# Hybrid attention, SSD and mLSTM layer in float32: the attention probabilities of heads 0 to 3 turned in one group, the scores of heads 4 to 7 one group later

## The chip, the cores and the metric

The kernel runs on one core of one Trainium2 chip. The metric is the device time of one execution in microseconds (us), the median of several runs. Times inside an execution are us from the first instruction of the profile.

The engines go by the profile's names: PE is TensorE (matrix products), PEld its weight loads, ACT is ScalarE, DVE is VectorE, POOL is GpSimd, SP is SyncE, which here issues the loads from memory. Each engine works through its own list of instructions in order, and waits at an instruction until the semaphores named there have reached their counts.

## The reference

One layer on 256 rows of 1024 float32 values. An input projection (1024 to 6168 columns, in 12 groups of 512 and a few small ones) feeds three mixers; their outputs are concatenated (2048), projected by `w_out`, added to `x`, and a gated feed-forward layer with a short convolution follows. The change is in the attention mixer. With 256 rows and blocks of 256 keys there is a single block, and no other block can be routed to, so that attention is a causal softmax over 8 heads of 64:

```
aq, ak = rmsnorm(aq, q_norm_w), rmsnorm(ak, k_norm_w)      # per head
s = q @ k.T * 64 ** -0.5
p = softmax(where(key <= query, s, -1e30))
y_att = p @ v                                              # 8 heads x 64 = 512
mix = concat([y_att, y_ssm, y_mlstm]);  x = x + mix @ w_out
x = x + conv_glu(rmsnorm(x, norm2_w), w_up, conv_w, conv_b, w_down)
```

## The kernel before

**Units.** All weights come in units of 128 x 2048 float32 (1 MB), numbered u = 0, 1, 2, ...: 0 to 23 are the input projection (two for each of the 12 groups), 24 to 31 the output projection, then the feed-forward layer. SP loads a unit into one of three raw slots as soon as the unit three before it is no longer needed there. ACT copies it to a rounded half `whi` (`split`, L456), DVE subtracts to get the rest `wlo` (`split`, L922; a few units go to POOL, none of those spoken of here), and PE forms each product as high x high + high x low + low x high. For units 20 to 23 (the gate z of the SSD mixer) `pairs` (L1533) does that with 32 products each, those of 512 columns at L1543 and L1546 and those of 256 at L1544; units 24 and on go through `rows_times_pair` (L1549; L1502 to L1504).

**Order.** Nothing is scheduled by a program: three tables, written out by hand with `at(u, job)`, say which small jobs each engine does around which unit. PE does unit u and then its jobs of u. ACT and DVE do, for each u, the jobs entered with `first_at(u, ...)`, then `split(u + 2)`, then those entered with `at(u, ...)`. So the split of unit 24 stands in slot 22 of ACT and DVE.

**Attention jobs, in the order in which a head h passes them.** PE `s_out(h)` (L1745): scores, 2 products of 64 x 128. DVE `p_mask(h)` (L1134; 4 operations, L1142 to L1145): scores plus mask, two maxima, their negatives; signal `p_masked`. ACT `p_exp(h)` (L622): two exponentials with their sums. DVE `p_scale(h)` (L1147): reciprocal and two multiplications; signal `p_scaled`. PE `pT_out(h)` (L1758): three 128 x 128 blocks turned, L1565. ACT `pT_copy(h)` (L629): copied to `pT`; signal `pT_copied`. PE `o_out(h)` (L1773): probabilities times v. For each pair r of heads ACT `att_hi(r)` (L635) and DVE `att_lo(r)` (L1154) split the result for the output projection. `pT` has four places. The four banks of the tiles `mx` hold in turn the scores, the turned probabilities and the outputs: scores of heads 4, 5, 6, 7 lie in banks 0, 1, 2, 3, turned heads 0, 1, 2, 3 in banks 2, 3, 0, 1, outputs of head pairs in banks 3 and 2. That is why `o_out(0)` waits for `p_masked` of all eight heads.

**Other jobs in the same slots.** The mLSTM rows: DVE `m_rows`, `m_ssq`, `m_gate` and ACT `m_norm` (squares, a table load, a root), then PE `ml_turn` (L1784, 8 blocks turned) and the splits `transposed_hi` (ACT, L476) and `transposed_lo` (DVE, L941). The gate: after each of units 20 to 23 ACT `z_low(i)` (L615) and DVE `z_sum(i)` (L1163) add the two halves; PE waits for `z_sum` before it writes into the same half of `pj` again (units 22 and 23, and unit 24, which also waits for `att_lo(0)` before its first product).

Of the kernel before, what the change touches and what calls it, by code (L numbers as in the profile page):

```python
# [34 lines left out]

def build(nc, A, out):
    _, T, D = A["x"].shape
    NT = T // P
    KD = D // P
    AW, DH = D // 2, 64  # L40
    AH = AW // DH
# [11 lines left out]
    assert (T, D, SH, AH, MH) == (256, 1024, 16, 8, 4) and FC % 2 == 0 and FJ % 2 == 1  # L53

    GROUPS, _, _ = columns(D, SH)
    NCONV = 5
    G_MV, G_AQ, G_AK, G_MO, G_AV, G_Z = 5, 6, 7, 8, 9, 10
# [8 lines left out]
    with ExitStack() as ctx:  # L66
# [3 lines left out]
        def sem(name):  # L70
            return ctx.enter_context(nc.semaphore(name))
# [101 lines left out]
        C_G, C_ENM, C_WI = (96, 100), (104, 108), 112  # L173

        _, p_n2, p_scw, p_scb, p_mcw, p_mcb, p_mn, p_sn = 0, 8, 16, 64, 76, 108, 116, 120
        p_fcw, p_fcb, p_qn = P, P + 3 * FC, P + 4 * FC
        p_b3 = p_qn + 2
# [16 lines left out]
        s = type("Signals", (), {name: sem(name) for name in names})  # L194
# [43 lines left out]
        def score_home(h):  # L238

            return pj[0][:, h * 512:h * 512 + 384] if h < 2 else bank[h % 2 if h < 4 else h - 4][:, 0:384]  # L240

        def turned_p(h):

            return bank[(2, 3, 0, 1)[h % 4]][:, 0:384]
# [203 lines left out]
        def _(act):  # L448
# [215 lines left out]
            def at(slot, job, *args):  # L664
                jobs.setdefault(slot, []).append((job, args))

            def first_at(slot, job, *args):
                first_jobs.setdefault(slot, []).append((job, args))
# [53 lines left out]
                at(19, p_exp, h)  # L722
            for h in (2, 3):
                at(20, p_exp, h)
            first_at(21, pT_copy, 0)
            first_at(21, pT_copy, 1)
            at(21, z_low, 0)
            at(21, m_norm, 1)
            first_at(22, z_low, 1)
            at(22, exp_table)  # L730
            at(22, pT_copy, 2)
            at(22, z_low, 2)
            at(22, pT_copy, 3)
            at(22, p_exp, 4)
            at(22, p_exp, 5)
            at(23, att_hi, 0)
            at(23, z_low, 3)
            at(23, att_hi, 1)
            at(23, p_exp, 6)
            at(23, p_exp, 7)  # L740
            at(23, transposed_hi, s.mlT_ps, s.mlT_hi, mixT_hi[:, 4:8, :], p_mn, 2)
            at(23, z_table)
            at(23, z_silu, 0)
# [152 lines left out]
        def _(dve):  # L896
# [315 lines left out]
            def at(slot, job, *args):  # L1212
                jobs.setdefault(slot, []).append((job, args))

            def first_at(slot, job, *args):
                first_jobs.setdefault(slot, []).append((job, args))
# [53 lines left out]
            at(21, z_sum, 0)  # L1270
            at(21, m_gate, 0)
            at(21, m_ssq, 1)
            first_at(22, p_mask, 4)
            first_at(22, p_mask, 5)
            first_at(22, z_sum, 1)
            at(22, m_gate, 1)
            at(22, z_sum, 2)
            at(22, p_mask, 6)
            at(22, p_mask, 7)
            at(22, p_scale, 4)  # L1280
            at(22, p_scale, 5)
            at(22, att_lo, 0)
# [215 lines left out]
        def _(pe):  # L1498
# [65 lines left out]
            def transpose(dst, src, k=P):  # L1564
                return nc.tensor.transpose(dst, src, ident[0:k, 0:k])  # L1565

            def mm(dst, a, b, start=True, stop=True):
                return nc.tensor.matmul(dst, a, b, start=start, stop=stop)  # L1568
# [176 lines left out]
            def s_out(h):  # L1745
                pe.wait_ge(s.qk_normed, 2)
                if h < 2:
                    pe.wait_ge(s.mo_ready, 1)
                elif h in (4, 5):
                    pe.wait_ge(s.p_masked, h - 1)  # L1750
                elif h >= 6:
                    pe.wait_ge(s.pT_copied, h - 5)
                hp = slice(64 * (h % 2), 64 * (h % 2) + 64)
                q, k = qkT[hp, h // 2, :], qkT[hp, 4 + h // 2, :]
                mm(score_home(h)[:, 0:P], q[:, 0:P], k[:, 0:P])
                mm(score_home(h)[:, P:384], q[:, P:T], k).then_inc(s.s_ps, 1)

            def pT_out(h):  # L1758

                pe.wait_ge(s.p_scaled, 2 * h + 2)  # L1760
                if h == 0:
                    pe.wait_ge(s.y_added, 4)
                elif h in (2, 3):
                    pe.wait_ge(s.p_masked, h + 3)
                elif h == 4:
                    pe.wait_ge(s.att_lo, 2)
                elif h >= 6:
                    pe.wait_ge(s.mlT_lo, 2 * h - 10)
                for i in range(3):
                    ins = transpose(turned_p(h)[:, i * P:(i + 1) * P], pr[h][:, i * P:(i + 1) * P])  # L1770
                ins.then_inc(s.pT_ps, 1)
# [32 lines left out]
            def at(slot, job, *args):  # L1804
                jobs.setdefault(slot, []).append((job, args))
# [19 lines left out]
            for h in range(4):  # L1825
                at(18, s_out, h)
            for h in range(4):
                at(20 + h // 2 * 2, pT_out, h)
                at(21, s_out, h + 4)
                at(23, o_out, h)  # L1830
                at(24, pT_out, h + 4)
            for h in range(4, AH):
# [237 lines left out]
```

## Time and profile before

| | us |
|---|---|
| median of 3 runs (lowest, highest) | 407.07 (406.83, 407.98) |
| the profiled execution: whole time | 407.2 |
| its span, first to last instruction | 404.8 |
| what lies around the span | 2.4 |
| PE busy in the span | 399.9 (99%) |
| DVE busy, ACT busy | 305.7 (76%), 260.9 (64%) |

The granted TensorE clock is 1.00 of full speed over the whole span. The profile shows instructions with start and length; where an engine sat idle before one, the row says for how long and what ended the idle time. The instruction behind one on ACT or DVE often starts about 0.1 us before the end that is shown for the first, since their ends overlap; so sums go by starts where both are shown. A product on PE has a modelled end, and only starts are used here. The places where units begin are seen on PE by the line: unit 22 starts at 154.51, unit 23 at 160.75, unit 24 at 168.85, unit 25 at 175.63.

### The profile page before, as it was taken

The page shows a single profiled execution, that of the slowest core. Times are in us where ns is not written, and L with a number is a line of the kernel's source. Part 1 is how long each engine was busy: PE and PEld are TensorE (multiplying, and loading weights), DVE is VectorE, ACT ScalarE, POOL GpSimd, SP SyncE. Part 2 cuts the span into 40 slices and gives each one's busy share as a digit, 9 for nine tenths or more (in the row PEclk, how much of TensorE's full clock was granted, in tenths as well). Part 3 has the DMA queues.
Part 4 walks back from the last instruction along what each step waited for, and adds up shares of the span by engine and source line. Part 5 has one row for each costly group of instructions (what it writes and reads, how often), then busy time and mean ns, then how long its engine had stood idle before and what let it go on. Part 6 is the DMA issues. An engine that isn't in the chain of part 4 may idle for free.

```text
span 404.8 us, 5999 instructions
## 1 busy us (share of the span) xinstructions
PE 399.9 (99%) x2247; PEld 345.3 (85%) x2247; DVE 305.7 (76%) x445; ACT 260.9 (64%) x361; POOL 48.1 (12%) x30
## 2 busy tenths in 40 slices
PE   8999999999999999999999999999999999999996
PEld 8998898888888888888888888888888888888885
DVE  3999886779585889979666678976777667776775
ACT  5979888883499866897536585555554565535540
POOL 3107975410011000000004000000000000000000
PEclk9999999999999999999999999999999999999999
DMA  8874673674453522346544255555545555365202
GB/s 303 288 280 147 257 274 117 254 241 191 172 223 119 194 104 105 104 157 238 191 172 178 106 207 209 207 204 212 170 149 202 204 207 205 123 211 193 97 0 104
DMA packets 12643, 74.08 MB, mean 183 GB/s; under 512 B 1336, under 2 KB 2768, under 8 KB 4432
## 3 DMA queue, kind: packets, MB, share of 16 engines
q1 hardware_dynamic: 12616, 73.81, 50.9%
q8 instruction: 13, 0.21, 0.2%
q14 instruction: 6, 0.05, 0.0%
q10 hardware_dynamic: 8, 0.00, 0.0%
HBM read 72.74 MB, written 1.07 MB: 182 GB/s over the span
## 4 chain that ended last, share of the span: by engine, by line
PE 96%; DVE 2%; ACT 1%; issue 0%; POOL 0%; ACTq 0%; POOLq 0%
PE pj L1543 25%; PE pj L1544 14%; PE pj L1502 8%; PE pj L1504 8%; PE pj L1503 8%; PE mx L1568 6%; PE mx L1504 6%; PE mx L1503 6%; PE mx L1502 6%; PE mx L1543 3%; PE mx L1565 2%; PE pj L1546 2%; PE mx L1544 1%; DVE acc L1010 1%; PE pj L1565 1%; PE pj L1613 1%
## 5 line engine op out<-in xcount | busy, mean ns | idle before, releaser
L1543 PE MATMUL pj<-hT,whi 128*128 128x512 f32 x468 | 163.5, 392 | 0.0
L922 DVE TENSOR_TENSOR wlo<-w_b,whi 128x2048 fp32r<-128x2048 f32 x55 | 125.9, 2290 | 48.1 <-ACT whi L456 48.1
L1544 PE MATMUL pj<-hT,wlo 128*128 128x256 f32 x496 | 139.1, 281 | 0.0
L456 ACT CAST whi<-w_b 128x2048 fp32r<-128x2048 f32 x63 | 120.3, 1909 | 28.5 <-PE pj L1504 23.0
L1543 PEld LDWEIGHTS pj<-hT,whi 128*128 128x128 f32 x468 | 87.6, 187 | 19.0
L1544 PEld LDWEIGHTS pj<-hT,wlo 128*128 128x128 f32 x496 | 93.6, 189 | 1.6 <-issue 0.5
L416 POOL TENSOR_TENSOR wlo<-w_b,whi 128x2048 fp32r<-128x2048 f32 x8 | 37.1, 4636 | 115.4 <-ACT whi L456 97.0
L838 ACT COPY st_b<-pj 128x512 f32<-128x512 f32 x22 | 12.9, 586 | 40.2 <-PE pj L1544 40.2
L1502 PE MATMUL pj<-whi,hT 128*128 128x512 f32 x96 | 38.2, 397 | 0.5 <-DVE acc L1010 0.5
L1504 PE MATMUL pj<-whi,hT 128*128 128x512 f32 x96 | 37.4, 390 | 0.0
L1503 PE MATMUL pj<-wlo,hT 128*128 128x512 f32 x96 | 37.4, 390 | 0.0
L1504 PE MATMUL mx<-whi,mixT_lo 128*128 128x512 f32 x86 | 33.6, 391 | 0.0
L1503 PE MATMUL mx<-wlo,mixT_hi 128*128 128x512 f32 x86 | 33.6, 391 | 0.0
L1502 PE MATMUL mx<-whi,mixT_hi 128*128 128x512 f32 x86 | 33.5, 389 | 0.0
L867 ACT ACTIVATE cb_b<-acc 128x512 f32<-128x512 f32 x10 | 6.3, 632 | 28.1 <-DVE acc L1425 28.0
L1409 DVE TENSOR_TENSOR mqkT<-st_b,pj 128x512 f32<-128x512 f32 x22 | 15.0, 683 | 11.3 <-ACT st_b L838 11.3
L1502 PEld LDWEIGHTS pj<-whi,hT 128*128 128x128 f32 x96 | 18.0, 188 | 4.5 <-DVE acc L1010 0.6
L1010 DVE SCALAR_TENSOR_TENSOR acc<-pj,par,acc 128x255 f32<-128x255 f32 (+2 forms) x42 | 18.2, 476 | 4.4 <-ACT acc L502 3.9
L1504 PEld LDWEIGHTS pj<-whi,hT 128*128 128x128 f32 x96 | 18.0, 188 | 3.8
L1503 PEld LDWEIGHTS pj<-wlo,hT 128*128 128x128 f32 x96 | 18.0, 188 | 3.5
L1425 DVE SCALAR_TENSOR_TENSOR acc<-gr,par,acc 128x255 f32<-128x255 f32 (+1 forms) x40 | 17.5, 479 | 2.4 <-ACT acc L843 1.2
L1502 PEld LDWEIGHTS mx<-whi,mixT_hi 128*128 128x128 f32 x86 | 16.1, 188 | 3.5
(283 smaller groups left out, 595.6 us busy)
## 6 DMA issues: line engine op xcount, KB each, us to landing
w_b<-in_w_in SPq DMA_DIRECT2D x23, 1024.0 KB, 4.9
w_b<-in_w_up SPq DMA_DIRECT2D x22, 1024.0 KB, 4.8
w_b<-in_w_down SPq DMA_DIRECT2D x11, 1024.0 KB, 4.8
w_b<-in_w_out SPq DMA_DIRECT2D x8, 1024.0 KB, 4.7
seg_b<-ld_rows SPq DMA_DIRECT2D x4, 512.0 KB, 6.9
x_pad<-in_x SPq DMA_DIRECT2D x2, 512.0 KB, 3.8
w_b<-in_w0c SPq DMA_DIRECT2D x1, 512.0 KB, 5.9
Wm_b<-m_rows_d SPq DMA_DIRECT2D x1, 512.0 KB, 5.4
```

Of the source, the lines that this page charges most:

```text
L416: nc.gpsimd.tensor_tensor(wlo[:, u % NR, :], wraw[:, u % NR, :], whi[:, u % NR, :].bitcast(F32), ALU.subtract).then_inc(s.lo_pool, 1)
L456: nc.scalar.copy(whi[:, slot, :], wraw[:, slot, :]).then_inc(s.hi_done, 1)
L922: nc.vector.tensor_tensor(wlo[:, slot, :], wraw[:, slot, :], whi[:, slot, :].bitcast(F32), ALU.subtract).then_inc(s.lo_done, 1)
L1010: ins = nc.vector.scalar_tensor_tensor(out=acc[:, b, i, back:T], in0=conv_block(g, b, i)[:, 0:T - back], scalar=par[:, w:w + 1], in1=acc[: ...
L1409: nc.vector.tensor_tensor(gv[:, h, :, :], low[:, h, :, :], high(h, 0), ALU.add).then_inc(s.summed, 1)
L1425: ins = nc.vector.scalar_tensor_tensor(out=acc[:, 0, k, back:T], in0=gr[:, k, 0:T - back], scalar=par[:, bass.ds(i * 2 + (p_fcw + FC * (2 ...
L1502: pe_mm(ps, a_hi, b_hi, start=start, stop=False, skip_group_check=shared)
L1503: pe_mm(ps, a_hi, b_lo, start=False, stop=False, skip_group_check=shared)
L1504: return pe_mm(ps, a_lo, b_hi, start=False, stop=stop, skip_group_check=shared)
L1543: ins = nc.tensor.matmul(ps, whi[:, slot, w], hT[:, k, :, :], start=k == 0, stop=False, skip_group_check=True)
L1544: ins = nc.tensor.matmul(ps[:, 0:T], wlo[:, slot, w], hT[:, k, 0, :], start=early, stop=k == KD - 1, skip_group_check=True)
L1568: return nc.tensor.matmul(dst, a, b, start=start, stop=stop)
```

## The change

Probabilities of heads 0 to 3 are turned in one group behind unit 21; before, 0 and 1 were turned behind unit 20 and 2 and 3 behind unit 22. Scores of heads 4 to 7 are formed behind unit 22; before, behind unit 21. ACT copies the four turned heads at the start of slot 22, and does the exponentials of heads 6 and 7 ahead of `att_hi(0)`. DVE masks heads 4 to 7 in a row behind the split of unit 24; before, 4 and 5 stood ahead of `z_sum(1)` and 6 and 7 behind `z_sum(2)`. Some waits change with it: `s_out(4)` and later wait for copies of turned heads (banks freed by those), and `pT_out(2)`, `pT_out(3)` no longer wait for masked heads.

```
--- before.py
+++ after.py
@@ -722,22 +722,20 @@
                 at(19, p_exp, h)
             for h in (2, 3):
                 at(20, p_exp, h)
-            first_at(21, pT_copy, 0)
-            first_at(21, pT_copy, 1)
             at(21, z_low, 0)
             at(21, m_norm, 1)
             first_at(22, z_low, 1)
+            for h in range(4):
+                first_at(22, pT_copy, h)
             at(22, exp_table)
-            at(22, pT_copy, 2)
             at(22, z_low, 2)
-            at(22, pT_copy, 3)
             at(22, p_exp, 4)
             at(22, p_exp, 5)
+            at(23, p_exp, 6)
+            at(23, p_exp, 7)
             at(23, att_hi, 0)
             at(23, z_low, 3)
             at(23, att_hi, 1)
-            at(23, p_exp, 6)
-            at(23, p_exp, 7)
             at(23, transposed_hi, s.mlT_ps, s.mlT_hi, mixT_hi[:, 4:8, :], p_mn, 2)
             at(23, z_table)
             at(23, z_silu, 0)
@@ -1270,13 +1268,11 @@
             at(21, z_sum, 0)
             at(21, m_gate, 0)
             at(21, m_ssq, 1)
-            first_at(22, p_mask, 4)
-            first_at(22, p_mask, 5)
             first_at(22, z_sum, 1)
-            at(22, m_gate, 1)
+            first_at(22, m_gate, 1)
+            for h in range(4, AH):
+                at(22, p_mask, h)
             at(22, z_sum, 2)
-            at(22, p_mask, 6)
-            at(22, p_mask, 7)
             at(22, p_scale, 4)
             at(22, p_scale, 5)
             at(22, att_lo, 0)
@@ -1746,10 +1742,8 @@
                 pe.wait_ge(s.qk_normed, 2)
                 if h < 2:
                     pe.wait_ge(s.mo_ready, 1)
-                elif h in (4, 5):
-                    pe.wait_ge(s.p_masked, h - 1)
-                elif h >= 6:
-                    pe.wait_ge(s.pT_copied, h - 5)
+                elif h >= 4:
+                    pe.wait_ge(s.pT_copied, min(h - 1, 4))
                 hp = slice(64 * (h % 2), 64 * (h % 2) + 64)
                 q, k = qkT[hp, h // 2, :], qkT[hp, 4 + h // 2, :]
                 mm(score_home(h)[:, 0:P], q[:, 0:P], k[:, 0:P])
@@ -1760,8 +1754,6 @@
                 pe.wait_ge(s.p_scaled, 2 * h + 2)
                 if h == 0:
                     pe.wait_ge(s.y_added, 4)
-                elif h in (2, 3):
-                    pe.wait_ge(s.p_masked, h + 3)
                 elif h == 4:
                     pe.wait_ge(s.att_lo, 2)
                 elif h >= 6:
@@ -1825,8 +1817,8 @@
             for h in range(4):
                 at(18, s_out, h)
             for h in range(4):
-                at(20 + h // 2 * 2, pT_out, h)
-                at(21, s_out, h + 4)
+                at(21, pT_out, h)
+                at(22, s_out, h + 4)
                 at(23, o_out, h)
                 at(24, pT_out, h + 4)
             for h in range(4, AH):
```

On ACT, at the end of slot 21 and in slot 22 (L615 is `z_low`, L633 `pT_copy`, L456 the first half of a split, L610 the table load of `exp_table`, L626 `p_exp`); + and - mark what was added and taken away:

```order
 L615 COPY sz_b<-pj 128x512
+L633 COPY xdt_b<-mx 128x384 x4
 L456 CAST whi<-w_b 128x2048
 L610 ACT_TABLE_LOAD
-L633 COPY xdt_b<-mx 128x384
-L615 COPY sz_b<-pj 128x512
-L633 COPY xdt_b<-mx 128x384
+L615 COPY sz_b<-pj 128x512
 L626 ACTIVATE seg_b,sums<-seg_b,sums 128x128
 L626 ACTIVATE seg_b,sums<-seg_b,sums 128x256
```

All four copies now stand ahead of the cast of unit 24; two of them came from slot 21, where they stood ahead of the cast of unit 23, and two from behind the cast of unit 24.

On ACT, in slot 23 (L456 is the cast of unit 25, L637 `att_hi`, L626 the exponentials of heads 6 and 7):

```order
 L456 CAST whi<-w_b 128x2048
-L637 CAST mixT_hi<-mx 128x256
-L615 COPY sz_b<-pj 128x512
-L637 CAST mixT_hi<-mx 128x256
 L626 ACTIVATE xw_b,sums<-xw_b,sums 128x128
 L626 ACTIVATE xw_b,sums<-xw_b,sums 128x256
 L626 ACTIVATE seg_b,sums<-seg_b,sums 128x128
 L626 ACTIVATE seg_b,sums<-seg_b,sums 128x256
+L637 CAST mixT_hi<-mx 128x256
+L615 COPY sz_b<-pj 128x512
+L637 CAST mixT_hi<-mx 128x256
```

The two `att_hi` and the `z_low(3)` between them moved behind four exponentials.

On DVE, in slot 22, before (the first four rows mask head 5; L1163 is `z_sum`, L922 the split of unit 24, L1114 to L1117 `m_gate(1)`, and the last row begins the mask of head 6):

```order
L1142 TENSOR_TENSOR cb_b<-mx,cmask 128x384
L1143 TENSOR_REDUCE sums<-cb_b 128x1
L1144 TENSOR_REDUCE sums<-cb_b 128x1
L1145 TENSOR_SCALAR sums<-sums 128x2
L1163 TENSOR_TENSOR sz_b<-pj,sz_b 128x512
L922 TENSOR_TENSOR wlo<-w_b,whi 128x2048
L1114 RECIPROCAL stat<-stat 128x4
L1116 TENSOR_TENSOR Wm_b<-Wm_b,stat 128x4x128
L1117 TENSOR_TENSOR Wm_b<-Wm_b,so_b 128x4x128
L1163 TENSOR_TENSOR sz_b<-pj,sz_b 128x512
L1142 TENSOR_TENSOR xw_b<-mx,cmask 128x384
```

And the same place on DVE now (lines there are two lower: L1161 is `z_sum`, L920 the split of unit 24, L1140 begins the mask of heads 4, 5 and, four rows later, 6):

```order
L1161 TENSOR_TENSOR sz_b<-pj,sz_b 128x512
L1112 RECIPROCAL stat<-stat 128x4
L1114 TENSOR_TENSOR Wm_b<-Wm_b,stat 128x4x128
L1115 TENSOR_TENSOR Wm_b<-Wm_b,so_b 128x4x128
L920 TENSOR_TENSOR wlo<-w_b,whi 128x2048
L1140 TENSOR_TENSOR seg_b<-mx,cmask 128x384
L1141 TENSOR_REDUCE sums<-seg_b 128x1
L1142 TENSOR_REDUCE sums<-seg_b 128x1
L1143 TENSOR_SCALAR sums<-sums 128x2
L1140 TENSOR_TENSOR cb_b<-mx,cmask 128x384
```

Two heads' masks moved from ahead of the split of unit 24 to behind it, `m_gate(1)` moved ahead of it, and `z_sum(2)` moved behind all four masks.

## Rows read from the trace of the kernel before

**Rows 1.** The page, busy time of each engine (us, share of the span, instructions).
```profile
PE 399.9 (99%) x2247; PEld 345.3 (85%) x2247; DVE 305.7 (76%) x445; ACT 260.9 (64%) x361; POOL 48.1 (12%) x30
```
**Rows 2.** Waits of PE, whole span: line, releaser, us in total, times, longest.
```profile
PE mx L1568 <- POOL ones L393: 1.1, 1, 1.1
PE pj L1502 <- DVE acc L1010: 0.5, 1, 0.5
```
**Rows 3.** Timeline of PE: start, us, engine, line, operation, tiles, shapes, count.
```profile
152.89 1.68 PE L1568 MATMUL mx<-xbcT 64*128 64x128 f32 x16
154.51 0.39 PE L1544 MATMUL pj<-hT,wlo 128*128 128x256 f32 x1
...
160.18 0.82 PE L1565 MATMUL mx<-ident,sz_b 128*128 128x128 f32 x6
160.75 0.36 PE L1544 MATMUL pj<-hT,wlo 128*128 128x256 f32 x1
...
166.50 1.57 PE L1568 MATMUL mx<-xdt_b,xbcT 128*64 128x256 f32 x16
...
168.85 0.48 PE L1502 MATMUL pj<-whi,mixT_hi 128*128 128x512 f32 x1
...
175.63 0.47 PE L1502 MATMUL pj<-whi,mixT_hi 128*128 128x512 f32 x1
```
**Rows 4.** Timeline of ACT; in brackets the idle time before and its releaser.
```profile
148.09 0.83 ACT L633 COPY xdt_b<-mx 128x384 f32<-128x384 f32 x2
148.82 1.91 ACT L456 CAST whi<-w_b 128x2048 fp32r<-128x2048 f32 x1
...
156.02 0.20 ACT L645 ACTIVATE stat<-stat 128x4 f32<-128x4 f32 x1 [2.98 <-DVE stat L1108]
...
156.59 1.91 ACT L456 CAST whi<-w_b 128x2048 fp32r<-128x2048 f32 x1
...
161.93 0.43 ACT L626 ACTIVATE seg_b<-seg_b,sums 128x128 f32<-128x128 f32 x1
...
163.70 1.91 ACT L456 CAST whi<-w_b 128x2048 fp32r<-128x2048 f32 x1
167.46 0.37 ACT L637 CAST mixT_hi<-mx 128x256 fp32r<-128x256 f32 x1 [1.85 <-PE mx L1568]
...
176.82 1.60 ACT L633 COPY xdt_b<-mx 128x384 f32<-128x384 f32 x4
```
**Rows 5.** Timeline of DVE, same columns.
```profile
149.48 0.69 DVE L1102 TENSOR_TENSOR Wm_b<-Wm_b,stat 128x512 f32<-128x512 f32 x1
150.75 2.29 DVE L922 TENSOR_TENSOR wlo<-w_b,whi 128x2048 fp32r<-128x2048 f32 x1 [0.58 <-ACT whi L456]
152.96 0.68 DVE L1163 TENSOR_TENSOR sz_b<-pj,sz_b 128x512 f32<-128x512 f32 x1
...
155.81 0.17 DVE L1108 TENSOR_SCALAR stat<-stat 128x4 f32<-128x4 f32 x1
...
163.47 0.55 DVE L1142 TENSOR_TENSOR xw_b<-mx,cmask 128x384 f32<-128x384 f32 x1
...
164.77 0.55 DVE L1142 TENSOR_TENSOR seg_b<-mx,cmask 128x384 f32<-128x384 f32 x1
...
166.00 0.17 DVE L1145 TENSOR_SCALAR sums<-sums 128x2 f32<-128x2 f32 x1
...
167.86 0.42 DVE L1156 TENSOR_TENSOR mixT_lo<-mx,mixT_hi 128x256 fp32r<-128x256 f32 x1 [0.39 <-ACT mixT_hi L637]
...
172.80 1.65 DVE L941 SCALAR_TENSOR_TENSOR mixT_lo<-mx,par,mixT_hi 128x256 fp32r<-128x256 f32 x4
```
**Rows 6.** Timeline of DVE and PE around the second wait of Rows 2.
```profile
69.77 1.38 DVE L1010 SCALAR_TENSOR_TENSOR acc<-pj,par,acc 128x254 f32<-128x254 f32 x3
...
71.20 0.50 PE L1502 MATMUL pj<-whi,hT 128*128 128x512 f32 x1 [0.46 <-DVE acc L1010]
```
**Rows 7.** Windows: the stretch behind that wait; the number behind POOL is the clock.
```profile
71.20:75.00 3.80, 3.80 (x17) 3.17 (x18) 2.75 (x2) 2.85 (x5) 1.88 (x1) 1.00 0.66 235
```

More of the change, by code:

```diff
@@ L724, in _ @@
                 at(20, p_exp, h)
-            first_at(21, pT_copy, 0)
-            first_at(21, pT_copy, 1)
             at(21, z_low, 0)
@@ L729, in _ @@
             first_at(22, z_low, 1)
+            for h in range(4):
+                first_at(22, pT_copy, h)
             at(22, exp_table)
-            at(22, pT_copy, 2)
             at(22, z_low, 2)
-            at(22, pT_copy, 3)
             at(22, p_exp, 4)
             at(22, p_exp, 5)
+            at(23, p_exp, 6)
+            at(23, p_exp, 7)
             at(23, att_hi, 0)
@@ L738, in _ @@
             at(23, att_hi, 1)
-            at(23, p_exp, 6)
-            at(23, p_exp, 7)
             at(23, transposed_hi, s.mlT_ps, s.mlT_hi, mixT_hi[:, 4:8, :], p_mn, 2)
@@ L1272, in _ @@
             at(21, m_ssq, 1)
-            first_at(22, p_mask, 4)
-            first_at(22, p_mask, 5)
             first_at(22, z_sum, 1)
-            at(22, m_gate, 1)
+            first_at(22, m_gate, 1)
+            for h in range(4, AH):
+                at(22, p_mask, h)
             at(22, z_sum, 2)
-            at(22, p_mask, 6)
-            at(22, p_mask, 7)
             at(22, p_scale, 4)
@@ L1748, in s_out @@
                     pe.wait_ge(s.mo_ready, 1)
[L1749 to L1752, printed above, removed]
+                elif h >= 4:
+                    pe.wait_ge(s.pT_copied, min(h - 1, 4))
                 hp = slice(64 * (h % 2), 64 * (h % 2) + 64)
@@ L1762, in pT_out @@
                     pe.wait_ge(s.y_added, 4)
-                elif h in (2, 3):
-                    pe.wait_ge(s.p_masked, h + 3)
                 elif h == 4:
@@ L1827, in _ @@
             for h in range(4):
-                at(20 + h // 2 * 2, pT_out, h)
-                at(21, s_out, h + 4)
+                at(21, pT_out, h)
+                at(22, s_out, h + 4)
                 at(23, o_out, h)
```

## The prediction, made before the changed kernel was run

> **What bounds the kernel now.** I read the page first: PE is busy 99% of the span [rows 1]. Then the waits of PE: there are two in the whole span, 1.1 us at the start and 0.5 us at 71 us, and none in the stretch of the change [rows 2]. So PE's own list is the bound; a reordering can gain only what it takes off that list, and loses whatever new wait it opens. The stretch is therefore read engine by engine, in the timelines of PE, ACT and DVE from 146 to 176 us [rows 3 to 5]. Two places there are already tight. The first output product starts at 166.50, and the mask of head 7, for which it waits, ends at 166.00 + 0.17 = 166.17 [rows 3, 5]. And ACT's `att_hi(0)` at 167.46 has waited 1.85 us for PE, DVE's `att_lo(0)` follows at 167.86 and ends at 168.28, and unit 24, which waits for it, starts at 168.85 [rows 3 to 5].
>
> **PE's own list.** Nothing is added or removed: twelve blocks turned, eight score products, in two groups instead of three. Turning two heads takes 0.57 us (160.18 to 160.75), the four scores 1.62 (152.89 to 154.51) [rows 3]. Without waits unit 22 would start at 154.51 - 1.62 + 0.57 = 153.46, 1.05 earlier, and unit 23 at 160.75 as now, since the scores come back behind unit 22. What one interruption less saves has no row of its own: at least nothing, at most one pair's whole 0.57 us if it were to hide beside the neighbours. I take 0, since the groups in the rows follow each other at their own pace with no gap to win; 0.57 stays as the far end.
>
> **ACT and DVE, step by step.** Behind an instruction on ACT or DVE the next may start 0.1 us before its shown end (148.09 + 0.83 against 148.82 [rows 4]); the sums use that.
>
> 1. Slot 21 of ACT loses two copies: the cast of unit 23 starts at 148.09 instead of 148.82 and ends at 150.00. DVE's split of unit 23 needs it and the end of `m_rows(1)` (149.48 + 0.69), so it starts near 150.09 instead of 150.75: 0.66 earlier [rows 4, 5]. With it everything on DVE up to `m_ssq(1)`, whose end moves from 155.98 to 155.32, and ACT's root from 156.02 to 155.36.
> 2. The cast of unit 24 followed the root by 0.57 (156.02 to 156.59 [rows 4]) and would now start at 155.93; but four copies stand ahead, 1.60 long in the row at 176.82, 1.50 with the overlap. It starts at 157.43 and ends at 159.34. Of the gain 0.66 - 1.50 leaves a loss of 0.84.
> 3. DVE meanwhile does `z_sum(1)` and `m_gate(1)`, which end well before. The split of unit 24 starts at 159.36, 2.21 later (150.75 to 152.96 [rows 5]) comes the first mask, at 161.57. A head takes 1.30 (163.47 to 164.77) and its signal comes 1.40 after its start (164.77 to 166.17). So `p_masked` reaches 6 at 164.27, 7 at 165.57 and 8 at 166.87, 0.70 later than before.
> 4. The added wait on PE: `o_out(0)` moves from 166.50 to 167.20. Queued behind it are all outputs, `ml_turn` and unit 24. Outputs and `ml_turn` take 168.85 - 166.50 = 2.35, so PE could start unit 24 at 169.55.
> 5. ACT is later still. The exponentials of head 5 start 0.04 after their mask (155.98 to 156.02 [rows 4, 5]), at 164.31; a head takes 0.885 ((163.70 - 161.93) / 2); then the cast of unit 25 (1.81) and now also heads 6 and 7 (1.77) stand ahead of `att_hi(0)`: 164.31 + 0.89 + 1.81 + 1.77 = 168.78, against 167.46. There it no longer waits for PE.
> 6. `att_lo(0)` starts 0.40 after that and takes 0.42 [rows 4, 5]: done at 169.60. How long PE needs from a signal to its product is bounded by two rows: 0.05 (DVE ends at 69.77 + 1.38, PE starts at 71.20 [rows 6]) and 0.33 (166.17 to 166.50). Unit 24 starts between 169.65 and 169.93. I take 0.33, which is the row with several signals, as here.
>
> So PE waits about 0.70 at `o_out(0)` and 0.38 more at unit 24: 169.93 - 168.85 = 1.08 us, with 0.80 as the other end. The Trainium skill (Advanced Engine Details and Errata, Network/Comms) gives 50 to 100 ns for a sequencer's reading of a semaphore; an estimate by that page would be 169.70 and a loss of 0.85, and only the first of the two rows agrees with it.
>
> **What else could be late, and is not.** Unit 22 now waits at 153.46 for `z_sum(0)`, which ends at 152.96 + 0.68 - 0.66 = 152.98, with 0.33 at 153.31: covered by 0.15. If that cover is gone, it costs nothing, because PE waits at `o_out(0)` for DVE anyway, up to 0.70. `s_out(4)` to `s_out(7)` wait for copies that end near 157.5, and PE comes there after 159. Unit 23 waits for `z_sum(1)`, done by 157, and starts at 160.75. Behind unit 24, `pT_out(7)` waits for `transposed_lo`: from `att_lo(0)` to its end DVE needs 172.80 + 1.65 - 167.86 = 6.59, so it ends at 169.18 + 6.59 = 175.77, and with 0.33 at 176.10; `pT_out(7)` stood one head, half of 0.57, ahead of 175.63, at 175.35, and comes at 175.35 + 1.08 = 176.43. Spare 0.33; past that each 0.1 costs 0.1. On SP the load of unit 26 waits for the split of unit 23 (0.66 earlier), that of unit 27 for the split of unit 24 (0.2 later), that of unit 28 for the split of unit 25, about 1.3 later; each is used two units on, over 10 us, so none is felt. Behind unit 25 PE has no wait to absorb the loss [rows 2], so it reaches the end.
>
> **Sum.** Profiled execution 407.2 + 1.08 = 408.3. It stands 0.13 above the median of the runs, 407.07; against that the forecast is 408.15, rounded 408.1, or 0.26% slower. What a measurement can tell from no change is about 0.3%, 1.22 us, so the forecast lies inside "same" and near its edge. Over a dozen links of 0.03 to 0.1 each I give it 407.7 to 408.6.
>
> **Rivals.**
> - *The chain closes up and the masks stay hidden.* If the masks or the casts run closer than the rows, or the four copies slip in earlier than the root, PE waits little. For it: the whole loss rests on overlaps of 0.1. Against it: before the change the wait of `o_out(0)` was already at its end, and DVE has net 0.70 more ahead of it. 0 to +0.4: 407.1 to 407.5.
> - *Slower: ACT wins nothing in slot 21.* If the cast of unit 23 can't start before 148.82, because its raw weights or PE's release of the slot come only then, step 1's 0.66 is gone and steps 2 to 6 are late by it: 1.08 + 0.66 = 1.74, 408.8. It decides from a cast of unit 23 that starts 0.2 later than 148.09, where the loss passes 1.22. Against it: in the row the cast follows the copies with no idle time, so it was ready; since when, the row does not tell.
> - *Slower: the clock falls.* PE stops twice within 3 us. After the only earlier stop inside the kernel, 0.46 us, the clock stayed at 1.00 [rows 6, 7]. If it fell to half, unit 24 and the turning behind it (168.85 to 175.63, 6.78 us) would take up to twice as long: +6.8 on top of 1.08, 415. The Trainium skill (TensorE: Matmul & The Clock Gate, A second HAM failure mode: psum-queue depth-cycling) tells of a kernel whose clock swung because PE paused briefly and often between groups; by that page these two new pauses would count against the change, and the trace so far does not bear it out.
> - *Faster: fewer groups on PE.* The far end of 0.57 with no wait opened gives 406.5, still inside 0.3%. More than 1.22 would have to come from a place that no row shows.
>
> **How the numbers follow.** Forecast 0.62, of which 0.14 lie above +1.22. Hidden 0.15. ACT wins nothing 0.18. Clock 0.02. Faster 0.03. Slower: 0.14 + 0.18 + 0.02 = 0.34. Faster 0.03. Same: 0.48 + 0.15 = 0.63. The range of 407.1 to 409.0 takes in the forecast's own range, both ends of PE's answer to a signal, the hidden case, and the slower one at 408.8; clock, faster and the tails are left out.
>
> **What would show it.** Right: a wait of PE of about 0.7 us ahead of the output products, released by DVE's last mask operation; a second of 0.1 to 0.4 ahead of unit 24, released by `att_lo`; the cast of unit 23 near 148.1 and that of unit 24 near 157.4; four masks in a row from 161.6; `att_hi(0)` near 168.8 with no idle time before it; PE's steps within units unchanged. Wrong: no wait of PE there (then DVE's row of masks was early or PE late), a cast of unit 23 at 148.8, a third wait at `pT_out(7)`, or a clock under 1.00 behind the waits.

## The result, and the profile after

| | before | after |
|---|---|---|
| median of 7 runs (lowest, highest), us | 407.01 (406.79, 408.25) | 407.95 (407.74, 409.35) |
| ratio, 95% interval | | 1.003 [1.0016, 1.0045] |
| the profiled execution, its span | 407.2, 404.8 | 407.74, 405.5 |

The changed kernel is 0.3% slower, with an interval that excludes no change and lies on both sides of the 0.3% named beforehand. 408.1 was predicted, for a loss of 1.08 us. Of its seven runs four took 407.74 to 407.95 and three 409.06 to 409.35, so the median is the longest of the shorter four.

Two executions differ by some tenths already in their first microseconds, so a loss is measured inside each profile. Unit 20 lies ahead of all that was changed; it starts at 140.75 before and 140.50 after, so 0.25 is added to a time of after to set it beside one of before. The last product of PE starts at 401.18 before and 401.84 after: 0.66 + 0.25 = 0.91 us lost. All of it lies between the starts of units 23 and 25, 175.63 - 160.75 = 14.88 before [rows 3] and 176.27 - 160.48 = 15.79 after. By unit 23 the whole of the turned groups and scores is done in both kernels, so this distance serves for the runs below, except that a wait of the scores, ahead of unit 23, must be added to it (the last two runs).

PE's waits over the whole span of the changed kernel (line, releaser, us in total, times, longest):

```profile
PE mx L1564 <- POOL ones L393: 1.1, 1, 1.1
PE mx L1564 <- DVE sums L1143: 0.5, 1, 0.5
PE pj L1498 <- DVE acc L1008: 0.5, 1, 0.5
PE mx L1564 <- DVE rdiag L1335: 0.2, 1, 0.2
```

Two are new against [rows 2] (lines of DVE are two lower now, those of PE four). The last lies at 6.38 us, far ahead of the change; a run of the kernel before with ACT's order changed in slot 23 has it too, so it comes and goes between executions. The other, of 0.5, belongs to the change. The timeline of PE after:

```profile
140.50 0.39 PE L1540 MATMUL pj<-hT,wlo 128*128 128x256 f32 x1
...
153.12 0.36 PE L1540 MATMUL pj<-hT,wlo 128*128 128x256 f32 x1
...
158.86 1.69 PE L1564 MATMUL mx<-xbcT 64*128 64x128 f32 x16
160.48 0.39 PE L1540 MATMUL pj<-hT,wlo 128*128 128x256 f32 x1
...
166.03 0.28 PE L1540 MATMUL pj<-hT,wlo 128*128 128x256 f32 x1
166.85 1.70 PE L1564 MATMUL mx<-xdt_b,xbcT 128*64 128x256 f32 x16 [0.54 <-DVE sums L1143]
168.48 1.09 PE L1561 MATMUL mx<-ident,Wm_b 128*128 128x128 f32 x8
169.47 0.47 PE L1498 MATMUL pj<-whi,mixT_hi 128*128 128x512 f32 x1
...
176.27 0.48 PE L1498 MATMUL pj<-whi,mixT_hi 128*128 128x512 f32 x1
```

It answers to [rows 3] and to two more rows of before:

```profile
166.29 0.28 PE L1544 MATMUL pj<-hT,wlo 128*128 128x256 f32 x1
...
168.00 1.09 PE L1565 MATMUL mx<-ident,Wm_b 128*128 128x128 f32 x8
```

The output products have a wait of 0.54 in brackets, counted from the modelled end of the product before them. By starts they come 166.85 - 166.03 = 0.82 behind the last product of unit 23, and before 166.50 - 166.29 = 0.21, so the wait is 0.61. Unit 24 has none in brackets, yet it comes 169.47 - 166.85 = 2.62 behind the output products, where [rows 3] have 2.35: a second wait of 0.27 that only the distance shows. Of it 0.13 lies in the output products themselves, which take 1.63 by starts (166.85 to 168.48) against 1.50 (166.50 to 168.00); why, no run shows.

DVE after; in brackets the idle time ahead of an instruction and its releaser:

```profile
149.84 2.28 DVE L920 TENSOR_TENSOR wlo<-w_b,whi 128x2048 fp32r<-128x2048 f32 x1
...
155.81 0.69 DVE L1161 TENSOR_TENSOR sz_b<-pj,sz_b 128x512 f32<-128x512 f32 x1 [0.75 <-ACT sz_b L615]
...
159.15 2.29 DVE L920 TENSOR_TENSOR wlo<-w_b,whi 128x2048 fp32r<-128x2048 f32 x1 [1.10 <-ACT whi L456]
161.36 0.55 DVE L1140 TENSOR_TENSOR seg_b<-mx,cmask 128x384 f32<-128x384 f32 x1
...
166.53 0.17 DVE L1143 TENSOR_SCALAR sums<-sums 128x2 f32<-128x2 f32 x1
...
168.94 0.42 DVE L1154 TENSOR_TENSOR mixT_lo<-mx,mixT_hi 128x256 fp32r<-128x256 f32 x1 [0.33 <-ACT mixT_hi L637]
```

DVE idles 0.75 and 1.10 us ahead of the split of unit 24, and that split and four masks, 7.55 us in a row, then end 0.15 before PE's product. ACT after:

```profile
147.84 1.90 ACT L456 CAST whi<-w_b 128x2048 fp32r<-128x2048 f32 x1
...
155.10 0.21 ACT L645 ACTIVATE stat<-stat 128x4 f32<-128x4 f32 x1 [3.06 <-DVE stat L1106]
155.21 0.57 ACT L615 COPY sz_b<-pj 128x512 f32<-128x512 f32 x1
155.68 1.62 ACT L633 COPY xdt_b<-mx 128x384 f32<-128x384 f32 x4
157.16 1.96 ACT L456 CAST whi<-w_b 128x2048 fp32r<-128x2048 f32 x1
...
168.56 0.35 ACT L637 CAST mixT_hi<-mx 128x256 fp32r<-128x256 f32 x1
```

The four copies fill the time of DVE's wait of 1.10 for the cast behind them; the 0.75 before it is a wait for `z_low(1)`, which stands ahead of the copies. `att_hi(0)` starts with no idle time before it, behind the exponentials.

The window over the stretch (us, then busy time and instructions of PE, PEld, DVE, ACT, POOL, then the clock and the DMA share):

```profile
150.00:176.00 26.00, 25.46 (x161) 21.48 (x160) 22.71 (x49) 20.76 (x40) 0.00 (x0) 1.00 0.32 109
```

The clock stayed at 1.00 through both waits.

### The profile page after: what moved, and what is told of

Its sections match the earlier page's. It is cut to its first block, busy times and chain, and to the rows that moved or that the text cites. A ratio compares the mean times of both kernels' runs of the same rounds, so it can differ in the third digit from the quotient of the medians.

```text
span 405.5 us, 5997 instructions
## 1 busy us (share of the span) xinstructions
PE 399.7 (99%) x2247; PEld 344.3 (85%) x2247; DVE 305.9 (75%) x445; ACT 261.2 (64%) x361; POOL 48.2 (12%) x30
## 4 chain that ended last, share of the span: by engine, by line
PE 86%; DVE 8%; ACT 3%; issue 2%; DMA 1%; ACTq 0%; DVEq 0%
PE pj L1539 21%; PE pj L1540 12%; PE pj L1498 8%; PE pj L1500 7%; PE pj L1499 7%; PE mx L1500 6%; PE mx L1499 6%; PE mx L1498 6%; PE mx L1564 4%; PE mx L1539 3%; PE mx L1561 2%; PE mx L1540 1%; ACT whi L456 1%; DVE wlo L920 1%; PE pj L1542 1%
## 5 line engine op out<-in xcount | busy, mean ns | idle before, releaser
L920 DVE TENSOR_TENSOR wlo<-w_b,whi 128x2048 fp32r<-128x2048 f32 x55 | 126.0, 2291 | 48.2 <-ACT whi L456 48.2
L456 ACT CAST whi<-w_b 128x2048 fp32r<-128x2048 f32 x63 | 120.2, 1908 | 28.6 <-PE pj L1500 23.1
```

Source lines behind the costliest of these rows:

```text
L456: nc.scalar.copy(whi[:, slot, :], wraw[:, slot, :]).then_inc(s.hi_done, 1)
L920: nc.vector.tensor_tensor(wlo[:, slot, :], wraw[:, slot, :], whi[:, slot, :].bitcast(F32), ALU.subtract).then_inc(s.lo_done, 1)
```

## The experiments

The theory after the result: PE loses 0.91 because DVE stands idle behind ACT's four copies and then has the split and four masks to do before the output products (first wait), and because ACT's exponentials of heads 6 and 7 stand ahead of `att_hi(0)` (second wait). Rivals: the regrouping on PE costs by itself; DVE's row of masks behind the split costs wherever the copies stand; ACT's order costs by itself. Each run was timed beside the kernel before (29 runs, median 407.08 in the first four, 406.98 in the last four). The changed kernel is the base of each edit, except where the name says "before".

| run | unit 23 to 25 | over 14.88 | median | ratio, 95% interval |
|---|---|---|---|---|
| changed kernel | 15.79 | +0.91 | 407.95 | 1.003 [1.0016, 1.0045] |
| `att_hi` first | 15.55 | +0.67 | 407.79 | 1.0029 [1.0015, 1.0043] |
| masks ahead of split | 16.02 | +1.14 | 408.26 | 1.0026 [1.0017, 1.0035] |
| the same, scales later | 15.58 | +0.70 | 408.8 | 1.0025 [1.0012, 1.0038] |
| gate behind split | 17.33 | +2.45 | 410.6 | 1.0086 [1.0069, 1.0102] |
| before, exponentials first | 14.88 | 0.00 | 407.19 | 1.0005 [0.9993, 1.0018] |
| scales later alone | 16.79 | +1.91 | 409.5 | 1.0048 [1.003, 1.0066] |
| copies behind cast | 15.00 | +0.12 | 407.26 | 1.0014 [1.0001, 1.0028] |
| the same, `att_hi` first | 14.99 | +0.11 | 407.32 | 1.0006 [0.9993, 1.0019] |

In the last two runs the scores wait 0.23 ahead of unit 23, which the distance leaves out, so their whole loss is about 0.35. The medians scatter more than the distances, and the ratio on record is not the quotient of two medians (408.8 over 407.08 would be 1.0042); verdicts go by the distances.

**`att_hi` first**, the second cause taken away:

```
 at(22, p_exp, 5)
-at(23, p_exp, 6)
-at(23, p_exp, 7)
 at(23, att_hi, 0)
 at(23, z_low, 3)
 at(23, att_hi, 1)
+at(23, p_exp, 6)
+at(23, p_exp, 7)
```

> The changed kernel with one part undone: in slot 23 of ACT att_hi(0), z_low(3) and att_hi(1) stand ahead of the exponentials of heads 6 and 7 again. Theory (two waits: 0.62 us at the output products for DVE's masks, then 0.27 more at unit 24 for att_lo behind ACT's exponentials): the first wait stays at 0.5 to 0.6, the second goes, att_hi(0) starts near 167.8 and unit 24 of PE near 169.20 instead of 169.47. Time 0.27 under the changed kernel, about 0.62 over before. Rival 1 (the regrouped list of PE costs by itself): unchanged, 0.9 over before. Rival 2 (ACT's order is the whole cost): no loss against before.

Its PE:

```profile
166.92 1.61 PE L1564 MATMUL mx<-xdt_b,xbcT 128*64 128x256 f32 x16 [0.55 <-DVE sums L1143]
168.46 1.09 PE L1561 MATMUL mx<-ident,Wm_b 128*128 128x128 f32 x8
169.31 0.48 PE L1498 MATMUL pj<-whi,mixT_hi 128*128 128x512 f32 x1
```

The first wait is unchanged, and unit 24 follows at 2.39, with 0.04 left of the second. The two causes are apart: 0.24 of the 0.91 is ACT's order.

**Masks ahead of split**, DVE's four masks entered with `first_at`:

```
 for h in range(4, AH):
-    at(22, p_mask, h)
+    first_at(22, p_mask, h)
```

> The changed kernel with the masks of heads 4 to 7 on DVE ahead of the split of unit 24 instead of behind it. The masks can start when the first scores are there, near 159.35, and p_masked reaches 8 near 164.65, so PE does not wait at the output products. If the wait at the output products is the cost by itself (rival), the loss falls from 0.9 to at most 0.3. Theory that DVE's list between 159 and 169 is what PE waits for, whatever stands first in it: split (2.2), masks (5.2), z_sum (0.6) and two scales (1.3) still stand ahead of att_lo(0), 9.3 us from 159.35, so att_lo(0) ends near 169.1 and unit 24 starts near 169.2: one wait of about 0.6 us at unit 24 in place of two, the time about 0.6 over before.

PE and DVE of that run:

```profile
166.69 1.57 PE L1564 MATMUL mx<-xdt_b,xbcT 128*64 128x256 f32 x16
168.19 1.09 PE L1561 MATMUL mx<-ident,Wm_b 128*128 128x128 f32 x8
170.17 0.47 PE L1498 MATMUL pj<-whi,mixT_hi 128*128 128x512 f32 x1 [0.89 <-issue]
```

```profile
160.26 0.56 DVE L1140 TENSOR_TENSOR seg_b<-mx,cmask 128x384 f32<-128x384 f32 x1 [1.76 <-PE mx L1564]
...
165.53 2.28 DVE L920 TENSOR_TENSOR wlo<-w_b,whi 128x2048 fp32r<-128x2048 f32 x1
...
169.65 0.42 DVE L1154 TENSOR_TENSOR mixT_lo<-mx,mixT_hi 128x256 fp32r<-128x256 f32 x1
```

A miss: the loss is 1.14, not 0.6. The output products no longer wait, but the split of unit 24 now stands between the masks and `att_lo(0)`, as expected, and the first mask comes 0.95 behind the start of the scores (PE 159.31), after 1.76 of idling. It had been expected 0.49 behind them (159.35 against 158.86 in the changed kernel), and that is most of the miss. The wait went from the output products to unit 24; its row names no engine as releaser, but `att_lo(0)` ends at 170.07, 0.10 ahead of it.

**The same, scales later**, with `p_scale(4)` and `p_scale(5)` moved behind `att_lo(1)` as well:

```
-at(22, p_scale, 4)
-at(22, p_scale, 5)
 at(22, att_lo, 0)
 at(22, z_sum, 3)
 at(22, att_lo, 1)
+at(22, p_scale, 4)
+at(22, p_scale, 5)
```

> As the run with the masks ahead of the split, and the scaling of heads 4 and 5 (1.3 us of DVE) moved behind att_lo(1). Theory: att_lo(0) follows att_hi(0) near 167.5 and ends near 167.9, so unit 24 starts without a wait at about 168.5; what is left is DVE's list at the next place, transposed_lo ending near 175.35 against PE's turning of head 7 near 175.1, a wait of 0.2 to 0.4. Time 0 to 0.4 over before. Rival (the regrouped list of PE costs by itself): 0.9 over before as the changed kernel.

```profile
166.15 1.57 PE L1564 MATMUL mx<-xdt_b,xbcT 128*64 128x256 f32 x16
167.66 1.09 PE L1561 MATMUL mx<-ident,Wm_b 128*128 128x128 f32 x8
168.50 0.48 PE L1498 MATMUL pj<-whi,mixT_hi 128*128 128x512 f32 x1
...
174.91 0.52 PE L1561 MATMUL mx<-ident,xw_b 128*128 128x128 f32 x3
175.69 0.52 PE L1561 MATMUL mx<-ident,seg_b 128*128 128x128 f32 x3 [0.27 <-DVE mixT_lo L939]
175.97 0.48 PE L1498 MATMUL pj<-whi,mixT_hi 128*128 128x512 f32 x1
```

Above the 0 to 0.4 expected, again by a wait one place on: output products and unit 24 are at their old distances, and the turning of heads 6 and 7 waits for `transposed_lo`, which the scales have pushed back.

**Gate behind split**, the last wait made larger: `m_gate(1)` back behind the split of unit 24, ahead of the masks.

```
-first_at(22, m_gate, 1)
+at(22, m_gate, 1)
```

> The changed kernel with m_gate(1) on DVE (three operations, 1.54 us) moved back behind the split of unit 24, so that it stands ahead of the four masks. Theory that PE waits for DVE's row of masks with no slack left: p_masked reaches 8 near 168.24 instead of 166.70, the output products start near 168.4 and unit 24 near 171.0; the time 1.54 over the changed kernel, about 2.4 over before. Rival (PE's own list, or something not on DVE, is the cost): no change against the changed kernel, 0.9 over before.

```profile
168.27 1.61 PE L1564 MATMUL mx<-xdt_b,xbcT 128*64 128x256 f32 x16 [2.09 <-DVE sums L1143]
```

The wait in brackets grew from 0.54 to 2.09 when DVE got 1.54 us more between split and masks (first mask 2.21 behind the split's start after, 3.75 here): what DVE does there reaches the distance whole (17.33 - 15.79 = 1.54).

**Before, exponentials first**: the changed order on ACT alone, in the kernel before.

```
+at(23, p_exp, 6)
+at(23, p_exp, 7)
 at(23, att_hi, 0)
 at(23, z_low, 3)
 at(23, att_hi, 1)
-at(23, p_exp, 6)
-at(23, p_exp, 7)
```

> The kernel before with one part of the change alone: the exponentials of heads 6 and 7 ahead of att_hi(0) on ACT. Theory (the order costs only because the masks are late): in the kernel before att_hi(0) starts at 167.46 after 1.85 us of waiting for PE; the exponentials of head 7 start at most 0.1 behind the mask that ends at 166.17, take 0.89 and are done by 167.2, so att_hi(0) stays at 167.46 and PE's products stand where they stood: loss 0, within 0.1, no wait of PE in the stretch, median about 407.1. Rival (the order of ACT costs by itself): att_hi(0) starts 0.3 to 0.9 later, unit 24 waits for att_lo(0), loss 0.2 to 0.8, median 407.3 to 407.9.

The distance is 14.88, to the hundredth that of before. ACT's order costs nothing unless the masks come late; the rival falls.

**Scales later alone**, the edit of `p_scale(4)` and `p_scale(5)` shown above, on the changed kernel and without that of the masks.

> The changed kernel with the two p_scale of heads 4 and 5 behind att_lo(1) on DVE. Theory (the second wait comes from ACT, where att_hi(0) starts at 168.56 behind the exponentials): DVE idles 0.33 before att_lo(0) as it is, so nothing changes: a wait of 0.5 to 0.6 at the output products and unit 24 0.2 to 0.3 late behind them, loss 0.9 as in the changed kernel, 407.9. Rival (DVE's list between the masks and att_lo(0) is the second wait): unit 24 comes 0.27 earlier, loss 0.65, as in the run with att_hi first.

```profile
169.82 0.47 PE L1498 MATMUL pj<-whi,mixT_hi 128*128 128x512 f32 x1
...
175.71 0.49 PE L1561 MATMUL mx<-ident,cb_b 128*128 128x128 f32 x3
176.57 0.41 PE L1561 MATMUL mx<-ident,xw_b 128*128 128x128 f32 x2 [0.36 <-DVE mixT_lo L939]
```

A miss of 1.0. What was asked came out by the theory: unit 24 still comes 2.61 behind the output products (167.21), so the second wait is not DVE's scales but ACT's. But the 1.31 us of scales went ahead of `transposed_lo`, which begins at 175.55, against 173.88 in the changed kernel (of the difference 0.35 was there at unit 20), and the turning of heads 6 and 7 waits for it: the queue behind the place an instruction is moved to had not been counted.

**Copies behind cast**, the first cause taken away:

```
-for h in range(4):
-    first_at(22, pT_copy, h)
+for h in range(4):
+    at(22, pT_copy, h)
 at(22, exp_table)
```

> The changed kernel with ACT's four copies of turned heads behind the cast of unit 24 instead of ahead of it. Theory (the loss comes from DVE's idle 0.75 + 1.10 us while ACT copies and casts): the cast starts 1.5 earlier, at about 155.7, the split of unit 24 follows m_gate(1) without idle at about 158.1, the masks run from 160.3 and the eighth is done by 165.6, ahead of the 166.2 at which PE can begin the output products; att_hi(0) starts near 167.5 and att_lo(0) is done 0.1 ahead of unit 24. Copies end near 159.1, so the scores may wait up to 0.25 for the fourth. Loss 0 to 0.25, median 407.1 to 407.4. Rival 1 (the regrouping itself, or one mask list behind the split, costs): the loss stays at 0.9, 407.9. Rival 2 (the scores wait for the copies instead): a wait of 0.5 or more at the score products, loss 0.5 or more.

PE and DVE:

```profile
158.80 1.93 PE L1564 MATMUL mx<-xbcT 64*128 64x128 f32 x16
160.65 0.39 PE L1540 MATMUL pj<-hT,wlo 128*128 128x256 f32 x1
...
166.49 1.57 PE L1564 MATMUL mx<-xdt_b,xbcT 128*64 128x256 f32 x16
167.99 1.09 PE L1561 MATMUL mx<-ident,Wm_b 128*128 128x128 f32 x8
168.84 0.48 PE L1498 MATMUL pj<-whi,mixT_hi 128*128 128x512 f32 x1
```

```profile
155.74 0.69 DVE L1161 TENSOR_TENSOR sz_b<-pj,sz_b 128x512 f32<-128x512 f32 x1 [0.75 <-ACT sz_b L615]
...
157.89 2.29 DVE L920 TENSOR_TENSOR wlo<-w_b,whi 128x2048 fp32r<-128x2048 f32 x1
160.09 0.55 DVE L1140 TENSOR_TENSOR seg_b<-mx,cmask 128x384 f32<-128x384 f32 x1
...
165.27 0.17 DVE L1143 TENSOR_SCALAR sums<-sums 128x2 f32<-128x2 f32 x1
```

The split lost its 1.10 of idle time, the masks end at 165.44, a microsecond ahead of the output products, and both waits are gone at once: the second needed the first. The 0.75 ahead of `z_sum(1)`, which the expectation had counted in, is still there, so it was no part of the loss. Left are 0.23 at the scores, which wait for the fourth copy (160.65 - 158.80 = 1.85, against 1.62 after), and 0.12 in the distance, of which 0.09 are products of unit 23 (5.84 to the output products, 5.75 in [rows 3]) that no row explains. The 0.23 is new, a price of moving the copies. Together it is a loss of 0.35 where the changed kernel has 0.91; the expected ceiling was 0.25. So regrouping and the row of masks, both kept whole here, cost at most that.

**The same, `att_hi` first**:

> The run before this one with att_hi(0) and att_hi(1) again ahead of the exponentials of heads 6 and 7. Theory: both causes are gone, no wait of PE at the output products or at unit 24; what is left is the scores' wait for the fourth copy, 0 to 0.25: the same as without this edit, within 0.1, median 407.1 to 407.4. Rival (ACT's order still counts there): 0.2 to 0.3 less than without it.

The distance is 14.99, 0.01 from that without it: ACT's order doesn't count once the masks are early. Neither version beats the kernel before; none can by much, since PE has no wait there to be rid of.

## Why the prediction was right, point by point

- *PE's list.* 0 taken. Unit 20 to unit 23: 160.48 - 140.50 = 19.98 after and 160.75 - 140.75 = 20.00 before. Groups merged save nothing that can be seen; the far end of 0.57 is refuted.
- *Steps 1 to 3, with 0.25 added to the times of after.* Cast of unit 23 at 148.09 (predicted 148.09), split 23 at 150.09 (150.09), cast of unit 24 at 157.41 (157.43), split at 159.40 (159.36), first mask at 161.61 (161.57), last mask's end at 166.95 (166.87). The rival "ACT wins nothing in slot 21" is refuted by the first of these.
- *Step 4.* Output products at 167.10 (167.20), a wait of 0.60 for 0.70. The last mask came 0.08 later than forecast, and PE answered it in 0.15 instead of 0.33, 0.18 less. So the wait of `o_out(0)` was not "already at its end" before the change, as the first rival has it: with an answer of 0.15 it had some 0.18 to spare.
- *Step 5.* `att_hi(0)` at 168.81 (168.78), without idle time, as said.
- *Step 6, the term that was mis-sized.* `att_lo(0)` ends at 169.61 (169.60), but unit 24 starts at 169.72, not at 169.93: PE answered the signal in 0.11, and the last mask's in 0.15, where 0.33 had been taken. The 0.33 was no answer to a signal: in [rows 3, 5] the output products begin 0.33 behind the mask without idle time in brackets, because PE had unit 23 to finish. The near end, 0.05, was the only row with a real wait. With 0.11 the sum gives 169.71 - 168.85 = 0.86, near the 0.91 measured. Choosing the row by how many signals it had, not by whether PE was waiting in it, put 0.22 too much into the sum.
- *What else could be late.* No third wait, as said. How thin that was, the run with the scales later alone shows: 1.3 us more on DVE there cost 1.0.
- *Rivals.* Hidden masks: refuted by the wait of 0.61. The clock: 1.00 throughout; also in the run with the gate behind the split, which waited 2.09 there.

The mechanism is borne out inside the profile, place by place. That the median came so near was in part luck: had one of the shorter four runs taken as long as the other three, it would have been about 409.06, past the 409.0 at which the range ended.

What stays open: the 0.09 by which unit 23's products run longer in the two runs with the copies behind the cast (5.63 from the first to the last of them; 5.54 before and 5.55 in the changed kernel), and the 0.13 by which the output products take longer in the changed kernel.

## What to carry to other kernels

A cast that another engine waits for shouldn't stand behind copies that nobody needs yet: here the change cost 0.91 with four copies ahead of the cast and 0.35 with them behind it. When moving work on an engine that is nearly full between two deadlines, list every deadline behind the new place, since a wait that is removed turns up at the next one (output products, unit 24, turned heads, in three of the runs). Take an engine's answer to a signal only from rows in which it sat idle for that signal. And measure a wait of PE from start to start: the idle time in brackets was 0.07 too short here.

## What the runs showed of the hardware

PE's answer to a signal, where PE was waiting for it: 0.14 to 0.15 us from the end of DVE's last mask operation to the output products (four runs), 0.10 to 0.11 from the end of `att_lo(0)` to unit 24 (four runs).

The end of an execution varies. The last operation on DVE, in the profile of the kernel before:

```profile
401.50 0.49 DVE L1485 SCALAR_TENSOR_TENSOR x_pad<-pj,stat,x_pad 128x256 f32<-128x256 f32 x1 [0.23 <-PE pj L1504]
```

and in that of the run with the scales later alone:

```profile
403.51 0.49 DVE L1481 SCALAR_TENSOR_TENSOR x_pad<-pj,stat,x_pad 128x256 f32<-128x256 f32 x1 [0.23 <-PE pj L1500]
```

From there to the end of the span it is 404.8 - 401.99 = 2.8 us and 408.3 - 404.00 = 4.3 us; no engine computes in that stretch, and the writes of the output to memory are still under way in it. The run with masks ahead and scales later has 4.6, the other seven profiles 2.8 to 2.9. How much of the spread between the times of one kernel is this end, no run shows. So a change of under 1 us is better read from distances between products than from medians of few runs.
